# Block compression as three-pass rounded products over both heads, with pages gathered earlier, and an earlier start of the feed-forward's down projection

**Profiler page.** The page is one execution under the profiler, slowest core; times in us unless marked ns, Lnnn a source line. Parts: engine busy times, 40 slices in busy tenths (PEclk is TensorE's granted clock), DMA queues, the critical chain, the costliest instruction groups (busy, mean ns, idle before and its releaser), DMA issues. The chain is left out here.

```text
span 2833.8 us, 46465 instructions
## 1 busy us (share of the span) xinstructions
PE 2610.4 (92%) x18550; PEld 2455.0 (87%) x18550; DVE 1586.6 (56%) x2908; ACT 1003.1 (35%) x2107; POOL 171.7 (6%) x226
## 2 busy tenths in 40 slices
PE   6999999999979997999689996797779999999998
PEld 6999999999969996998566773696679999999997
DVE  7766766644264211343477762665586676665434
ACT  6333333411145222221366661443453333332112
POOL 0000000000100000110200004130200000000002
PEclk9999999999989998998599997798989999999999
DMA  3222222522035425130310005303012222233221
GB/s 99 80 80 71 79 81 73 196 78 77 1 126 105 60 85 175 37 95 5 104 23 23 8 1 195 122 12 107 16 50 81 69 81 80 72 125 119 77 77 64
DMA packets 121992, 220.24 MB, mean 78 GB/s; under 512 B 12834, under 2 KB 76754, under 8 KB 120242
## 3 DMA queue, kind: packets, MB, share of 16 engines
q1 hardware_dynamic: 115922, 201.51, 22.5%
q10 hardware_dynamic: 2880, 9.07, 0.8%
q0 software_dynamic: 2976, 6.68, 0.7%
HBM read 170.80 MB, written 48.24 MB: 77 GB/s over the span
## 5 line engine op out<-in xcount | busy, mean ns | idle before, releaser
L684 PE MATMUL ffn_gate_up<-ffn_h_hi,ffn_w 128*128 128x272 f32 x1912 | 560.8, 293 | 47.4 <-DVE ffn_w L842 34.0
L686 PE MATMUL ffn_gate_up<-ffn_h_hi,ffn_w 128*128 128x272 f32 x1912 | 557.6, 292 | 0.0
L685 PE MATMUL ffn_gate_up<-ffn_h_lo,ffn_w 128*128 128x272 f32 x1912 | 555.0, 290 | 0.0
L684 PEld LDWEIGHTS ffn_gate_up<-ffn_h_hi,ffn_w 128*128 128x128 f32 x1912 | 364.0, 190 | 51.4 <-DVE ffn_h_lo L837 20.2
L685 PEld LDWEIGHTS ffn_gate_up<-ffn_h_lo,ffn_w 128*128 128x128 f32 x1912 | 365.0, 191 | 0.0
L686 PEld LDWEIGHTS ffn_gate_up<-ffn_h_hi,ffn_w 128*128 128x128 f32 x1912 | 364.2, 191 | 0.0
L1044 DVE SCALAR_TENSOR_TENSOR x<-ffn_down,x 128x364 f32<-128x364 f32 (+1 forms) x240 | 126.4, 534 | 308.7 <-PE ffn_down L256 308.7
L842 DVE TENSOR_TENSOR ffn_w<-ffn_w_raw,ffn_w 128x512 fp32r<-128x512 f32 x264 | 181.1, 687 | 96.9 <-ACT ffn_w L550 96.7
L550 ACT ACTIVATE ffn_w<-ffn_w_raw 128x512 fp32r<-128x512 f32 x264 | 160.1, 624 | 90.3 <-PE ffn_down L686 78.7
L684 PE MATMUL ffn_down<-ffn_h_hi,ffn_w 128*128 128x272 f32 x552 | 163.0, 295 | 6.3 <-DVE ffn_w L842 5.9
L254 PE MATMUL mix_ps<-h_mix_hi,mix_w_hi 128*128 128x364 f32 x480 | 160.4, 334 | 8.3 <-issue 6.3
(11 more groups left out here) (532 smaller groups left out, 6174.3 us busy)
## 6 DMA issues: line engine op xcount, KB each, us to landing
ffn_w_raw<-in_w_ffn_in SPq DMA_DIRECT2D x88, 512.0 KB, 3.9
scratch_ffn_act<-ffn_prod SPq DMA_DIRECT2D x88, 272.0 KB, 2.6
ffn_h_raw<-scratch_ffn_act SPq DMA_DIRECT2D x44, 544.0 KB, 7.0
mix_w_lo<-in_w_mix SPq DMA_DIRECT2D x20, 512.0 KB, 3.8
ffn_h_raw<-in_w_ffn_out SPq DMA_DIRECT2D x16, 512.0 KB, 9.3
ssd_pages<-in_cmp_pages SPq DMA_DIRECT2D x64, 128.0 KB, 2.1
ffn_w_sum<-in_w_ffn_out SPq DMA_DIRECT2D x14, 512.0 KB, 11.2
scratch_x<-x SPq DMA_DIRECT2D x1, 4368.0 KB, 18.6
```

Source lines behind the costliest of these rows:

```text
L684: pe.matmul(out, hi, x_hi, start=start, stop=False, skip_group_check=chained)
L685: pe.matmul(out, hi, x_lo, start=False, stop=False, skip_group_check=chained)
L686: mm = pe.matmul(out, lo, x_hi, start=False, stop=stop, skip_group_check=chained)
```

**Starting point.**

| | us |
|---|---|
| time, median of 3 runs | 2833.52 (2833.27 to 2840.51) |
| the profiled execution | 2835.47 (span 2833.8) |
| TensorE busy | 2610.4 (92% of the span) |
| VectorE busy | 1586.6 (56%) |
| ScalarE busy | 1003.1 (35%) |
| compression products, first to last start | 1136.9 to 1351.3 |

**Computes.**

```python
def swiglu_ffn(x, g, w_in, w_out):
    h = rmsnorm(x, g) @ w_in
    gate, up = jnp.split(h, 2, axis=-1)
    return (jax.nn.silu(gate) * up) @ w_out

def compress(rows, pe, w1, w2):      # CMP_BLOCK 32, CMP_STRIDE 16, CMP_HIDDEN 256, HEAD_DIM 64
    ...
    chunks = rows[:, :nch * CMP_STRIDE].reshape(bsz, nch, CMP_STRIDE, NSA_KV_HEADS, HEAD_DIM)
    pe_r = pe.reshape(r, CMP_STRIDE, HEAD_DIM)
    w1_r = w1.reshape(r, CMP_STRIDE, HEAD_DIM, CMP_HIDDEN)
    hid = jnp.einsum('bnsgd,sdh->bngh', chunks[:, :n_cmp] + pe_r[0][:, None, :], w1_r[0])
    for j in range(1, r):
        hid = hid + jnp.einsum('bnsgd,sdh->bngh', chunks[:, j:j + n_cmp] + pe_r[j][:, None, :], w1_r[j])
    return jax.nn.silu(hid) @ w2

past_c = pool_c[page_table].reshape(bsz, PAST_LEN, 2, NSA_KV_HEADS, HEAD_DIM)
kc = compress(full_c[:, :, 0], pe_k, w1_k, w2_k)
vc = compress(full_c[:, :, 1], pe_v, w1_v, w2_v)
```

**Patch.** In the scan stage the 32 fp32 units become 32 half units of eight steps, each step three rounded products over both heads together: 400 columns where the positions and the prompt are in, 256 else. All keys come first, then all values. The pages of all sequences are gathered into a DRAM buffer during the projection, four pages a weight tile, and the scan stage loads them in eight transfers. ScalarE rounds and VectorE splits the pages, the prompt's rows, the positions and the first-layer weights. One buffer each of `exp_acs` and `cb_masked` is left of two. In both feed-forwards the first two k tiles of the down projection are loaded, rounded and split among the steps of the last block, and TensorE waits for each k tile instead of the whole chunk.

```diff
+                sp.wait_ge(m_ready, made_at[U - 2, "M2"])
+                sp.wait_ge(act_stored, 16 * 2 * first_k[2])
+                load_act(0)
+                load_act(1)
                 sp.wait_ge(w_ready, N * FT)
                 load_down(0)
                 sp.wait_ge(m_ready, made_at[U - 2, "M7"])
-                load_act(0)
-                load_act(1)
-                sp.wait_ge(m_ready, made_at[U - 1, "M2"])
-                load_down(1)
-                store(U - 2)
-                sp.wait_ge(act_stored, 16 * (U - 1))
                 for i in range(2, 5):
                     load_act(i)
+                sp.wait_ge(m_ready, made_at[U - 1, "M2"])
+                for i in range(1, 4):
+                    load_down(i)
                 sp.wait_ge(m_ready, made_at[U - 2, "M4"])
                 for i in range(5, 7):
                     load_act(i)
+                store(U - 2)
+                sp.wait_ge(m_ready, made_at[U - 1, "M5"])
+                for i in range(4, 6):
+                    load_down(i)
                 sp.wait_ge(m_ready, made_at[U - 1, "M7"])
-                for i in range(2, 7):
-                    load_down(i)
+                load_down(6)
                 store(U - 1)
...
+                    if u == U - 1:
+                        round_act(0)
                     act.wait_ge(m_ready, made_at[u, "M6"])
                     if u > 2:
                         act.wait_ge(c12_done, u - 2)
                     else:
                         act.wait_ge(first_steps, 2 * N)
                     act.activation(v[:], p_bank[:, 0:COLS], ACT.Copy).then_inc(v_copied, 1)
+                    if u == U - 1:
+                        round_down(0)
                     act.wait_ge(m_ready, made_at[u, "M5"])
                     act.wait_ge(prod_ready, 2 * u if u > 2 else 2)
                     act.activation(u22[:], r_bank[:, 0:COLS], ACT.Copy).then_inc(m5_copied, 1)
                     if more:
                         round_w(f + 1, S1)
                         round_w(f + 1, S3)
+                round_act(1)
+                round_down(1)
                 gate(U - 1)
-                for i in range(FT):
-                    sem, count = landing(a_landed, i)
-                    act.wait_ge(sem, count)
-                    act.activation(act_part(i, 0), act_part(i, 2), ACT.Copy).then_inc(k_hi_ready, 1)
-                    sem, count = landing(d_landed, i)
-                    act.wait_ge(sem, count)
-                    act.activation(wide(weight_part(i, 0)), wide(weight_part(i, 2)), ACT.Copy).then_inc(k_hi_ready, 1)
+                for i in range(first_k[1], FT):
+                    round_act(i)
+                    round_down(i)
...
+                        if n == 0:
+                            pe.wait_ge(k_ready, split_at(c, i))
...
-                    pe.wait_ge(k_ready, 2 * first_k[c + 1])
...
+                    if u == U - 1:
+                        split_act(0)
+                        split_down(0)
...
+                split_act(1)
                 c12(U - 1)
+                split_down(1)
                 scale_gate(U - 1)
                 scale_twice(U - 1)
                 multiply(U - 1)
...
+        raw = sb("pages", [P, 2, PAGES, 2 * PAIR_STEPS, PAGES])
+        first_width = OWN_COLS + PART_COLS
+        first_place = 2 * PAIR_STEPS * first_width
+        places = first_place + OVERRUN + 2 * PAIR_STEPS * PART_COLS + OVERRUN
+        (hi_plain, pages_hi), (lo_plain, pages_lo) = (
+            in_two_types(nc, ctx, f"ssd_pages_{part}", [P, places]) for part in ("hi", "lo"))
+        w_hi = sb("cmp_w_hi", [P, W_QUARTERS, QUARTER], F32R)
+        w_raw, w_lo = in_two_types(nc, ctx, "ssd_cmp_w_lo", [P, W_QUARTERS, QUARTER])
...
+                def load_pages(m):
+                    kv, part = divmod(m, N_PARTS)
+                    if m:
+                        sp.wait_ge(pages_split, 2 * m)
+                    if m < N_PARTS:
+                        sp.wait_ge(pages_gathered[part], 16 * PART_PAGES)
+                    sp.dma_start(raw[:].rearrange("p s j r n -> p (s j) (r n)"), gathered[kv, part]
+                                 ).then_inc(pages_landed, 16)
+
...
+                def half_unit(j):
+                    m, hh, later = j // 4, j // 2 % 2, j % 2
+                    w, bank, place, first = 2 * width(m), hp[j // 2 % 2], quarter(j) % W_QUARTERS, first_of(m)
+                    if j in TURN_AT:
+                        turn_rows(TURN_AT[j])
                     if j in OUT_AT:
                         outputs(OUT_AT[j])
-                    if j in (0, 4):
-                        pe.wait_ge(w_landed[kv], 32)
-                    if j >= 2:
-                        pe.wait_ge(hid_read, j - 1)
+                    pe.wait_ge(w_split, quarter(j) + 1)
+                    if j % 2 == 0 and j >= 4:
+                        pe.wait_ge(hid_read, j // 2 - 1)
                     if j == 0:
-                        pe.wait_ge(zeroed, 1)
-                        pe.wait_ge(pos_landed, 16)
-                    if j % PART_UNITS == 0:
-                        pe.wait_ge(pages_landed[part], 2 * PAGES * 16)
-                    pe.matmul(hp[j % 2][:, 0:1 + w], zeros[:, 0:P], zeros[:, 0:1 + w], start=True, stop=False)
-                    for k in range(2 * PAIR_STEPS):
-                        later, r = divmod(k, PAIR_STEPS)
-                        mm = pe.matmul(hp[j % 2][:, 1 - later:1 - later + w].rearrange("p (b n) -> p b n", n=PAGES),
-                                       w1s[:, kv, k, hh * P:(hh + 1) * P],
-                                       pages[:, pages_of(part), kv, r, g, :],
-                                       start=False, stop=k == 2 * PAIR_STEPS - 1)
-                    mm.then_inc(hid_ps, 1)
-
-                def outputs(n):
-
-                    part, first, seqs = OUT_ROUNDS[n]
-                    w, made = len(seqs) * N_CHUNK, hid_of(part)
-                    pe.wait_ge(hid_ready, (part + 1) * PART_UNITS)
-                    if n:
-                        pe.wait_ge(out_ready, n)
-                    for g in range(2):
-                        for hh in range(2):
-                            pe.matmul(op[g * HEAD_DIM:(g + 1) * HEAD_DIM, 0:w], w2s[:, 0, hh, :],
-                                      made[:, 0, hh, g, first:first + w], start=hh == 0, stop=hh == 1)
-                    for b in range(len(seqs)):
+                        pe.wait_ge(cleared, 4)
+                    if own(m) and j % 4 == 0:
+                        pe.wait_ge(own_ready, 2 + 2 * (m // N_PARTS))
+                        pe.wait_ge(pos_split, 1 + m // N_PARTS)
+                    if j % 4 == 0:
+                        pe.wait_ge(pages_split, 2 * m + 2)
+                    for r in range(PAIR_STEPS):
+                        c, k = slice(first + r * w + later, first + (r + 1) * w + later), slice(r * P, (r + 1) * P)
+                        mm = passes(pe, bank[:, 0:w], w_hi[:, place, k], w_lo[:, place, k], pages_hi[:, c], pages_lo[:, c],
+                                    later == 0 and r == 0, later == 1 and r == PAIR_STEPS - 1)
+                    if later:
+                        mm.then_inc(hid_ps, 1)
+
...
+                def round_weights(q):
+                    act.wait_ge(w_landed[q % W_QUARTERS], 16 * (q // W_QUARTERS + 1))
+                    act.activation(w_hi[:, q % W_QUARTERS], w_raw[:, q % W_QUARTERS], ACT.Copy).then_inc(w_hi_ready, 1)
+                def round_pages(m, s):
+                    act.wait_ge(pages_landed, 16 * (m + 1))
+                    act.activation(seq_columns(pages_hi, m, s), raw[:, s], ACT.Copy).then_inc(pages_hi_ready, 1)
+                def round_own(n):
+                    act.wait_ge(shuffled, n + 1)
+                    act.activation(own_columns(pages_hi, n), turned_rows(n), ACT.Copy).then_inc(own_hi_ready, 1)
+                def round_positions(kv):
+                    act.wait_ge(pos_landed, 16 * (kv + 1))
+                    act.activation(columns_of(pages_hi, 0)[:, :, 0:POS_COLS], pos, ACT.Copy
+                                   ).then_inc(pos_hi_ready, 1)
 
...
+                def half_unit(j):
+                    if j % 2:
+                        hidden(j // 2)
+                    if j in SECOND_OWN_AT:
+                        round_own(SECOND_OWN_AT[j])
+                    if j == 11:
+                        round_positions(1)
+                    m = j // 4 + 1
+                    if m < 2 * N_PARTS and j % 4 < 2:
+                        round_pages(m, j % 4)
+                    if j < 2:
+                        round_weights(2 + j)
+                    if j in (13, 15):
+                        load_weights(j - 9)
+                        load_weights(j - 8)
+                    if j in (14, 16):
+                        round_weights(j // 2 - 3 + j // 16)
+                        round_weights(j // 2 - 2 + j // 16)
+                    if j == 19:
```

(185 more changed lines are left out.)

275 lines of the change are left out of this document (124 added, 151 removed).

**Outcome.** Slower: a run takes 1.3% more time than it did.

| | before | after |
|---|---|---|
| time, median, us | 2833.77 (2833.27 to 2840.51) | 2872.73 (2866.74 to 2875.89) |
| ratio | | 1.0133, 95% interval 1.0114 to 1.0151 |
| the profiled execution, us | 2835.47 | 2873.97 (span 2872.3) |

What follows compares the result with a forecast made beforehand. TensorE was taken to bound the kernel, in the compression's stretch and at the feed-forward's joint. Compression brings 35 - 13 = 22 us, the joint 15: 2833.5 - 22 - 15 = 2796 us, range 2778 to 2818.

Steps and rivals of the forecast that it cites:

- the gathers of the pages under the projection: Projection: page gathers run under it because its weight tiles are fetched ahead; charged 1 us.
- The compression's products: Scan stage: 138.5 us of products become 768 rounded products of 104 us, so 35 us go.
- The later start: Scan stage: some seven pieces in series before the first product, prompt rows loading behind pages; charged 6 us.
- Waits of the scan itself: Scan stage: less cover for the scan's own chain and the second set of weights; charged 6 us.
- The joint between the feed-forward's last block and its down projection: Both feed-forwards: splitting the first tiles inside the last block removes most of TensorE's 13.6 us waits and low clock; 15 us.
- The way to a slower time: 64 short-packet gathers starve the projection 2 us a tile over 16 tiles, single buffers stall the scan; near 2850, slower 0.03.

**Why the prediction missed.**

The prediction was 2796 us, 38 less than before; measured were 2872.73, 39 more. The main cause is one term of the sum: the gathers of the pages under the projection, which it priced at 1 us. They are 64 transfers of 128 KB, each with a pattern whose first dimension is the page's two halves, and such a transfer is worked off by only about two of the 16 DMA engines; the projection's weights wait behind it on SyncE's queue. The projection grew from 309.6 to 384.0 us, by 74.5. With nothing changed but the order of the gathers' dimensions, the 128 rows first and the two halves second, the same kernel took 2796.88 us, 0.9864 of before (0.9847 to 0.9880), and the projection 309.6 us.

**The step that failed: "the gathers run under the projection, whose weight tiles are fetched ahead; I take 1 us".** It looked at how far ahead the weights are fetched, and not at how long the queue takes for what now stands between two of them. In the changed kernel an issue of a gather took 1.58 us (median; at most 3.3), a group of four 9 to 11 us, and two weight tiles mostly lay 13 to 20 us apart where TensorE uses one up in 12. The four gathers' 1024 packets alone, at the 85 a microsecond that the trace shows, fill the queue for an estimated 12 us. No depth of prefetch helps against a queue whose work for a tile is longer than the tile. TensorE waited 57.8 us for weights that were split late (2.2 before).

**Why an issue was so slow.** It wasn't the traffic: with the gathers on GpSimd's queue the projection took 320.6 us and the kernel 2806.65, and with no gather at all the kernel took 2796.65, as long as with the rows first. It wasn't the number of transfers or table reads, nor the bytes: gathering half of each page took 0.49 us an issue, and so did whole pages in 128 runs of 1 KB (2793.78 and 2792.73 us, one run each). It wasn't the number of runs: 256 runs of 512 B with the rows first took 0.54 us. What is left is the leading dimension of 2. In a stretch where the queue moved nothing but the gathers' packets it did the work of 2.3 of the 16 engines (14.3%); with the rows first, in a like stretch, of 5.6 (35.3%), with packets that took the same 27 ns each. The Trainium skill, DMA: Bandwidth & Descriptors, section "Why a DMA increments its semaphore by 16 and not by 1", says that a transfer is put on the largest number of engines, 16 at most, that divides the slowest dimension of both its patterns; that is 2 for a page in halves first and 16 for rows first. The runs agree with it: 1.58 us an issue with 2 leading, 0.54 us with 128 leading, and in the packets' records of the changed kernel mostly two packets of 512 B, 2.5 in the mean, are under way at once (8.0 with the rows first). The records don't name the engines, so which two they were isn't seen.

**The second part of the loss is the clock.** TensorE's waits for split weights in the projection grew by 55.6 us, the stage by 74.5. The rest is TensorE's clock: after a wait of 4.8 us products of 364 columns followed each other by 0.30 us, at a granted clock of 0.50, and then by 0.165, at 1.00. TensorE's busy time over the projection was 311.2 us, at a granted clock of 0.89, where it had been 290.4, at 0.97, for the same products.

**The compression's products: right in kind, the size a little off.** Foretold were 138.5 us turning into 104, by 0.12 us for a product of 256 columns and 0.18 for one of 400. Their busy time, clearing products included, went from 143.5 to 113.2 us, so 30 us and not 35. At full clock the two products did follow each other by 0.12 and 0.18 us; but the granted clock over the stretch was 0.92 (0.95 before), and 400 columns took 0.33 us where it was low. The sum had left the clock out.

**The later start: wrong in sign.** 6 us of delay were charged for pieces rounded and split ahead of the first product. The first product began 23.7 us after the stage's first transfer, where it had been 31.1 us: one transfer of 1 MB stands first in place of a row of small ones, and fewer weights have to be there. Which of the two did it wasn't tried.

**Waits of the scan itself: about right.** Charged were 6 us. From the first to the last of the compression's products TensorE's idle time went from 6.1 us (214.6 less 208.5 busy) to 13.9 (196.2 less 182.3). The waits in it (total us, times, longest) are:

```profile
PE ssd_ys_ps L1467 <- issue: 6.7, 2, 6.5
PE ssd_ys_ps L1448 <- issue: 3.3, 1, 3.3
PE ssd_hid_ps L254 <- DVE ssd_pages_lo_r L1640: 2.2, 1, 2.2
PE ssd_hid_ps L254 <- DVE ssd_cmp_w_lo_r L1625: 1.9, 1, 1.9
PE ssd_ys_ps L1478 <- DVE ssd_seg L1774: 1.9, 1, 1.9
```

The two largest stand at the scan's own products, and the view names no releaser for them. Together the stage came out at 234.3 us, 26.6 less; the sum had 22 or 23 for it. That this is near is luck in part: the products gave 5 us less than foretold, TensorE's other work in the stretch took 4 us more (65.0 to 69.1), and the start gave 13 us more than charged. So it is luck too that the kernel with the rows first came out at 2796.88 us, within 1 us of the predicted time.

**The joint between the feed-forward's last block and its down projection: right.** Foretold were 15 us for both feed-forwards. With this part of the change alone the kernel took 2821.88 us against 2836.71 of before, a ratio of 0.9943 (0.9926 to 0.9960), 11 to 21 us; the trace has 13. In the changed kernel the 13.6 us of waits for split down weights are down to 0.7, new waits of 3.3 us for VectorE's additions to x have come in the same stretches, and the clock of the slice around the first joint is up from 0.91 to 1.00.

**The way to a slower time** that the prediction named, gathers in short packets on the weights' queue, is what happened, at over twice its price: it had 32 us for the projection and counted on a stall of the scan, whose stage got shorter instead. It blamed the packets' length, which wasn't the cause: packets of 512 B cost nothing with the rows first. With a chance of 0.03 for slower it was held for far too unlikely: nothing had priced a transfer of this shape.

With the gathers on GpSimd's queue the projection kept 11 us. They arose at its end: TensorE waited 5.8 us for one late weight tile (0.5 with the rows first) and 8.6 us between the stages (3.4 in the changed kernel and with the rows first). The last gather there was issued 8 us before the scan's first transfer, and single gathers took up to 26.6 us to land; that the end hangs on them is likely and not shown. What stays open is which two engines the slow gathers used.

**What to carry to other kernels.**

Before work is put on a queue that feeds a bound engine, add up what the queue has to do in one period of that engine, with the issue time of that very shape: the same bytes cost 1.58 us or 0.54 here. Write a transfer's patterns with the dimension of 128 first and not one of 2; on this case's evidence it is the first thing to try when issues stretch (1.58 us here) while the DMA engines are less than half busy (0.29 to 0.44). A starved TensorE loses twice, in the wait and in the clock behind it: 56 us more of waits made 75 us of time.

**What the runs showed of the hardware that was not expected.**

- One order of dimensions in a DRAM-to-DRAM transfer of 128 KB set the issue time on SyncE: a median of 1.58 us with 2 leading, 0.54 us with 128 leading, the same 256 runs of 512 B. With 2 leading the queue moved 85 packets of 512 B a microsecond, two or three at once for 88% of the time in which any was under way; a packet took 27 ns (median) either way. Other issues on that queue stretched with it: a bias row's store behind a group of gathers took 2.9 to 3.1 us, with the rows first mostly 0.6.
- Moving the slow gathers to GpSimd's queue gave back 63 us of 74 though they run beside the same weights. The Trainium skill, DMA: Bandwidth & Descriptors, section "Issuing engines are not separate DMA queues", holds that issuing from several engines saves only the issuing sequencer's time, which it calls usually small. Here that time was the bottleneck, 9 to 11 us for four gathers in a tile of 12: the trace agrees in what is saved, and the size wasn't small. GpSimd's own issues of these gathers took 1.07 us each:

```profile
L2006 POOL DMA_DIRECT2D scratch_pages<-in_cmp_pages x64: 1067/1067/1291, 888.2 to 1102.7; - x64
```
